# Even mixer: the decay tables of a pair of retention heads are asked for two pairs ahead

### What does this kernel compute?

```python
def retention(q, k, v):                 # 8 heads, chunks of 64
    ...
    log_g = jnp.log(1.0 - 2.0 ** (-5.0 - jnp.arange(H, dtype=jnp.float32)))
    dmat = jnp.where(rel >= 0, jnp.exp(jnp.maximum(rel, 0.0)[None] * log_g[:, None, None]), 0.0)
    ...
    inner = jnp.einsum('bnihd,bnjhd->bnhij', qc, kc) * dmat.astype(q.dtype)
    inner = jnp.einsum('bnhij,bnjhe->bnihe', inner, vc)
    def step(S, xs):
        cross = jnp.einsum('bihd,bhde->bihe', qn, S) * q_dec[None, :, :, None]
        S = S * c_dec[None, :, None, None] + jnp.einsum(
            'bjhd,bjhe->bhde', kn * k_dec[None, :, :, None], vn)
        return S, cross
    ...

def even_mixer(h, w_in, a_qn, a_kn, w_out, top_k):
    aq, ak, av, iq, ik, iw, bq, bk, bv, bg = split_cols(h @ w_in, EVEN_SIZES)
    ...
    ya = dsa_attention(...)             # sparse attention, 8 heads
    yb = retention(...)
    yb = rms_norm_2(yb).astype(h.dtype).reshape(B, L, -1) * jax.nn.silu(bg)
    return jnp.concatenate([ya, yb], axis=-1) @ w_out
```

### Which lines change?

The four buffers are filled with the tables of pairs 0 and 1 ahead of the woven part. When the `retain` step of pair t has been planned, the tables of pair t + 2 are asked for; they go into the buffers that pair t uses, so that load waits for the products of pair t on VectorE. The unit no longer asks whether the ring of decay buffers is open. The first four loads wait for `h_ready[KC - 1]`, the mark on which the mixer's other tables also wait.

```diff
@@ even_mixer @@
                 meta_done = []
 
+                decays = {}
+
+                def fetch_decay(t):
+
+                    decs = [decay.take() for _ in range(2)]
+                    decays[t] = decs, [load(dec[:, :], ins["decay"][:, hd * 432:(hd + 1) * 432], f"decay{di}",
+                                            [dfree, h_ready[KC - 1]]) for hd, (di, dec, dfree) in zip((2 * t, 2 * t + 1), decs)]
+
+                for t in range(2):
+                    fetch_decay(t)
+
                 def retention_unit(t):
                     (qi, q), (ki, k), vs, gs, qk_marks, vg_marks = heads[t]
                     marks = qk_marks + vg_marks
-                    while not (decay.open(2) and psum.open(2) and probs.open(2)):
+                    while not (psum.open(2) and probs.open(2)):
                         yield True
-                    decs, banks, ps = ([r.take() for _ in range(2)] for r in (decay, psum, probs))
-                    loads = [load(dec[:, :], ins["decay"][:, hd * 432:(hd + 1) * 432], f"decay{di}", [dfree, tm])
-                             for hd, (di, dec, dfree) in zip((2 * t, 2 * t + 1), decs)]
+                    banks, ps = ([r.take() for _ in range(2)] for r in (psum, probs))
+                    decs, loads = decays.pop(t)
                     st = add("retain", q=q, k=k, o=[b[1] for b in banks], p=[p[1] for p in ps], decay=[d[1] for d in decs],
                              ready=flat(marks), free=flat([b[2] for b in banks]), pfree=flat([p[2] for p in ps]),
                              decay_ready=loads, scored=sig("ret_scored"), done=[sig("ret_decayed", 2) for _ in range(2)])
                     for i in range(2):
                         psum.free[banks[i][0]], decay.free[decs[i][0]] = [st.done[i]], [st.done[i]]
                     bq.free[qi] = bk.free[ki] = [st.scored]
+                    if t + 2 < 4:
+                        fetch_decay(t + 2)
                     yield True
```

### What does the profiler show before the change?

The page is one execution under the profiler, slowest core; times in us unless marked ns, Lnnn a source line. Parts: engine busy times, 40 slices in busy tenths (PEclk is TensorE's granted clock), DMA queues, the critical chain, the costliest instruction groups (busy, mean ns, idle before and its releaser), DMA issues. The chain is left out here.

```text
span 1646.6 us, 29353 instructions
## 1 busy us (share of the span) xinstructions
PE 1535.7 (93%) x11701; PEld 1467.5 (89%) x11701; DVE 991.9 (60%) x1779; ACT 818.4 (50%) x1488; POOL 396.3 (24%) x392
## 2 busy tenths in 40 slices
PE   5888999888989999999988899999999998899999
PEld 5777988778879999998877799999999997799999
DVE  5767646776657665547544365655556555766653
ACT  4646546556556444434544354444544445564442
POOL 2543314533313221211112142211222120142200
PEclk8999999999999999989998899999999999999999
DMA  6323635323525555543333265555555554255564
GB/s 208 115 95 99 200 102 161 128 97 109 180 78 179 171 176 168 180 134 127 103 101 107 81 191 173 175 170 177 179 172 174 174 175 139 78 180 184 188 188 132
DMA packets 73943, 244.74 MB, mean 149 GB/s; under 512 B 9168, under 2 KB 12496, under 8 KB 73808
## 3 DMA queue, kind: packets, MB, share of 16 engines
q1 hardware_dynamic: 73808, 242.87, 46.9%
HBM read 241.79 MB, written 1.05 MB: 147 GB/s over the span
## 5 line engine op out<-in xcount | busy, mean ns | idle before, releaser
L1447 PE MATMUL bank<-xa_hi,w_hi 128*128 128x272 f32 (+1 forms) x2136 | 628.9, 294 | 17.0 <-DVE w_lo L1718 14.3
L1718 DVE TENSOR_TENSOR w_lo<-w_raw,w_hi 128x1024 fp32r<-128x1024 f32 (+2 forms) x472 | 577.8, 1229 | 94.3 <-ACT w_hi L1593 93.8
L1449 PE MATMUL bank<-xa_hi,w_lo 128*128 128x272 f32 (+1 forms) x2136 | 618.3, 289 | 0.0
L1448 PE MATMUL bank<-xa_lo,w_hi 128*128 128x272 f32 (+1 forms) x2136 | 617.8, 289 | 0.0
L1593 ACT ACTIVATE w_hi<-w_raw 128x1024 fp32r<-128x1024 f32 (+2 forms) x472 | 470.6, 1003 | 139.8 <-PE bank L1449 118.6
L1447 PEld LDWEIGHTS bank<-xa_hi,w_hi 128*128 128x128 f32 x2136 | 409.9, 192 | 28.2 <-DVE w_lo L1718 16.2
L1448 PEld LDWEIGHTS bank<-xa_lo,w_hi 128*128 128x128 f32 x2136 | 409.4, 192 | 0.7
L1449 PEld LDWEIGHTS bank<-xa_hi,w_lo 128*128 128x128 f32 x2136 | 409.4, 192 | 0.0
L1447 PE MATMUL bank<-ffn_hi,w_hi 128*128 128x272 f32 (+1 forms) x704 | 201.7, 287 | 0.0
L1448 PE MATMUL bank<-ffn_lo,w_hi 128*128 128x272 f32 (+1 forms) x704 | 201.3, 286 | 0.0
L1449 PE MATMUL bank<-ffn_hi,w_lo 128*128 128x272 f32 (+1 forms) x704 | 200.9, 285 | 0.0
(11 more groups left out here) (314 smaller groups left out, 2030.3 us busy)
## 6 DMA issues: line engine op xcount, KB each, us to landing
w_raw<-in_ffn_in SPq DMA_DIRECT2D x176, 512.0 KB, 3.6
w_raw<-in_ffn_out SPq DMA_DIRECT2D x64, 512.0 KB, 3.5
w_raw<-in_w_in SPq DMA_DIRECT2D x48, 512.0 KB, 3.5
w_raw<-in_ev_in SPq DMA_DIRECT2D x41, 512.0 KB, 3.5
w_raw<-in_ffn_out SPq DMA_DIRECT2D x32, 384.0 KB, 4.0
w_raw<-in_w_out SPq DMA_DIRECT2D x16, 512.0 KB, 4.0
w_raw<-in_od_in SPq DMA_DIRECT2D x10, 512.0 KB, 3.8
w_raw<-in_w_xk SPq DMA_DIRECT2D x8, 512.0 KB, 3.4
```

Source lines behind the costliest of these rows:

```text
L1447: eng.matmul(o, w_h, a_h, start=first, stop=False)
L1448: eng.matmul(o, w_h, a_l, start=False, stop=False)
L1449: return eng.matmul(o, w_l, a_h, start=False, stop=last)
L1718: eng.tensor_tensor(st.dst, st.src, st.hi.bitcast(F32), ALU.subtract).then_inc(S["lo"], 1)
```

### How long did it take before?

| | |
|---|---|
| median of 3 runs | 1647.35 us (1647.11 to 1653.21) |
| the profiled execution, its own time | 1648.42 us |
| its span | 1646.6 us |
| TensorE (PE) busy | 1535.7 us, 93% |
| VectorE (DVE) busy | 991.9 us, 60% |
| ScalarE (ACT) busy | 818.4 us, 50% |
| mean granted TensorE clock | 0.97 of full |
| 740 to 900 us, PE busy of each 40 us | 36.30, 37.09, 34.54, 34.82 |
| 900 to 940 us, PE busy of 40 us | 32.93 |
| 940 to 980 us, PE busy of 40 us | 40.00 |
| 740 to 960 us, SyncE's queue waiting for `w_lo` (L1718) | 202.0 us in 46 waits |
| decay tables: 8 loads, issue to landing | 3.6 / 4.0 / 4.7 us (least, median, most) |
| decay tables: first and last issue | 760.8 and 918.1 us |

### Faster or slower?

The kernel now needs 1.1% less time.

The change made the kernel faster: 1632.63 us median (1631.49 to 1633.66, four runs) against 1650.28 us (1647.11 to 1655.12, four runs) for the kernel before, a ratio of 0.9886 with a 95% interval of 0.9857 to 0.9915 (the two medians divided give 0.9893). The two profiled executions have spans of 1646.6 and 1631.8 us, so the traces show 14.8 us of the 17.65 us between the medians. The profiled execution of before (1648.42 us) is one of the quicker ones of its kernel, and that of the change (1633.66 us) is the slowest of its four.

The account below looks back on a forecast made before the run. TensorE was taken to set the pace, pausing while VectorE waited for late decay tables. Pauses gave 10.5 us and clock 1.5 us, less about 1 us for early loads: 1636.5 us predicted, between 1630.5 and 1643.

Parts of the forecast that it names:

- The bound: Around the retention units: TensorE sets the pace, while VectorE waits 18.1 us over four pairs for late decay tables.
- The pauses, 10.5 us expected: TensorE's idle ahead of the values' products: 8.2 us goes at pairs 0 to 2, 2.3 us at the last.
- The clock, 1.5 us expected: Values' matmuls of the last two pairs: shorter pauses may keep the clock up, regaining 1.5 us.
- The last pair: Values could start at 920.3 instead of 922.64, giving 2.3 us; its twelve matmuls lose 2 us to low clock.
- The cost of four early table loads, 1 us expected: Four early decay table loads stand among the weights and cost about 1 us once.
- The queue that is held: Table requests for pairs 2 and 3 hold the queue until pairs 0 and 1 are multiplied; should cost nothing.
- The slower side: a denser TensorE gets less clock: Across the mixer, denser TensorE gets less clock, losing more than 10.5 us: 1651 us; chance of slower 0.04.

### Why was the prediction right, and its clock term too small?

The main cause of the gain: VectorE no longer stands waiting for a decay table (18.1 us over four pairs before, none after), so TensorE hardly pauses ahead of the products with the values (11.3 us before, 1.8 us after), and the stretches at the lower clock that two of these pauses brought are gone with them. In the two traces the mixer's part got 16.2 us shorter, 8.8 us of it TensorE's idle time and 7.4 us matmuls that ran at a higher clock; 4.6 us of the 7.4 lie behind the pauses of pairs 1 and 2. When the pauses were put back by extra work on VectorE, with all tables early, the kernel took 1652.72 us against 1652.63 us for the kernel before on the same chip; when the late transfers were put back with nobody waiting for them, it took 1634.12 us. It is the wait, and not the traffic.

Point by point:

- **The bound.** The prediction had TensorE as the pace and VectorE waiting for a late table. Right: after the change only 1.8 us of TensorE's waits for these products are left.
- **The pauses, 10.5 us expected.** Measured: 9.5 us less waiting for the products (11.3 less 1.8), 8.8 us less idle when both traces are cut at the same instructions. The miss is at pair 0, where all of 2.18 us was to go, because a weight tile lies between scores and values, and 1.08 us stayed. VectorE works through the selection of the sparse attention there and starts the product at 763.58 us without idle, while TensorE, not slowed in this execution ahead of it, is ready at 763.21 us. At the last pair 2.3 us were expected and 3.05 - 0.76 = 2.29 us came.
- **The clock, 1.5 us expected.** This term was mis-sized: 7.4 us in the traces. The prediction looked only at the twelve matmuls with the values. But a slow stretch, once begun, also covers the weight tiles behind them: at 875 to 882 us of the kernel before, the granted clock was 0.51 over the whole seven microseconds. With pauses put back by extra work on VectorE that added 9.4 us of waiting, the span grew by 18.5 us, so each microsecond of pause cost about two: cut at the same instructions, 9.2 us more idle and 10.4 us more busy time.
- **The last pair.** The prediction hoped for 2 us from a higher clock at each of the last two pairs. Pair 2 gave it (4.51 to 2.41 us). The last pair did not, 4.51 us both times: TensorE pauses 2.84 us for GpSimd's gate just ahead of its scores, and the change leaves that pause alone.
- **The cost of four early table loads, 1 us expected.** None showed. From 700 to 740 us TensorE is busy for all 40.00 us in both traces, at 0.87, with 161 instead of 137 GB/s. With all eight tables loaded ahead in one go, into eight buffers, the kernel took 1633.93 us.
- **The queue that is held.** It was argued that requests for pairs 2 and 3, which wait for products of pairs 0 and 1, cost nothing. Right: the queue waits 3.8 us for them, and the kernel with eight buffers, which has no such wait, took 0.9880 of the time before where the changed one took 0.9886, the same within the intervals.
- **The slower side: a denser TensorE gets less clock.** The opposite came. Between the same instructions, from the load of the mixer's other tables to 37 us behind the last pair, TensorE was busy 93% of the time instead of 90%, and its granted clock rose in each of the five stretches, from 0.89, 0.95, 0.92, 0.86 and 0.86 to 0.91, 0.97, 0.96, 0.95 and 0.87.

The number came inside the range: 1636.5 us was the centre and 1632.63 us was measured. The gain itself was forecast at 11 us, from a median of 1647.35 us over three runs. It came at 14.8 us between the traces and at 17.65 us between the medians, with 1650.28 us over four runs for the kernel before. The profiled execution of before was 2 us under the median of its kernel and that of the change 1 us above, so a gain read from these two traces is rather small.

Two pages of the Trainium skill bear on this. "TensorE: Matmul & The Clock Gate", section "HAM oscillation — how this bites in real kernels", tells of a kernel in which TensorE's waits for transfers throttle its clock, so that work after each wait begins slow. The run with the pauses put back agrees, with granted clocks of 0.57, 0.62 and 0.57 behind three of its waits and 18.5 us of span for 9.4 us of waits, and adds that the waiting need not be for a transfer. "DMA: Bandwidth & Descriptors", section "Rules for kernel authors", advises to issue a transfer early, compute, and wait on its semaphore late. The traces agree, -14.8 us of span.

What stays open: when a slow stretch begins. Before pair 0 the kernel before had the low clock from 759 to 762 us, ahead of the pause in question, and the changed kernel had none there, with the same wait of 1.5 us for GpSimd shortly ahead of both. With only the first two pairs asked for ahead, a slow stretch stood at 761 to 764 us, and none followed a pause of 2.70 us at pair 2. So of the 7.4 us the 1.5 us ahead of pair 0's products can't be put down to a pause that the change removed, and with the pauses put back that part did not return (54.87 us busy against 54.88). Nor can the 1.2 us between the values of pairs 0 and 1. Right behind its pause of 2.18 us at pair 0 the kernel before kept the full clock; its slow stretch came only some 20 us later, behind a wait of 2.71 us for ScalarE that both kernels have, and was longer than the changed kernel's (granted clock 0.66 over 784 to 794 us against 0.79 over 784 to 792 us). That leaves 4.6 us, 1.69 behind the pause of pair 1 and 2.95 behind that of pair 2. Behind the last pair nothing changed. With the pauses put back the busy time grew by more than it had shrunk, 10.4 us, of which 2.9 us came behind pair 0, where the kernel before had lost none. So how much clock a pause costs varies from one execution to the next.

### What carries over to other kernels?

A load that stands directly ahead of its first use in an in-order queue pays twice: the queue issues it only when the weight request in front has its buffer, and then the transfer takes 3.6 to 4.7 us to land. If the buffers exist already, ask for the table a unit ahead; a request that waits for a buffer cost nothing here, where the requests behind it wait for later work of the same engine. And when a pause of TensorE is to be priced, look at the granted clock of the whole stretch after it and not only at the first matmuls: here four pauses put back cost about twice their length.

### What did the runs show of the hardware?

I had not expected how much clock pauses this short can cost. Four pauses of 2.3 to 3.3 us, made by extra work on VectorE alone, were followed by granted clocks of 0.57, 0.62 and 0.57 over eight to nine microseconds at the first three. The link is not strict: with only the first two pairs asked for ahead, a pause of 2.70 us had the full clock after it, and so had one of 2.18 us in the kernel before.
